# Expert gate and up weights fetched as two k-tiles by 1,024 columns in place of four by 512

### Which function is being tuned?

```python
def swiglu(h, w_gate, w_up, w_down):
    return (silu(h @ w_gate) * (h @ w_up)) @ w_down

for layer in range(2):
    x = mixer_block(x, ...)          # retention, block attention, gated MLP
    h = rmsnorm(x, ffn_norm)
    if layer == 0:
        x = x + swiglu(h, w_gate, w_up, w_down)
    else:                            # top 2 of 8 experts, softmax of the two logits
        x = x + sum(gate[e] * swiglu(h, we_gate[e], we_up[e], we_down[e]) for e in range(8))
return rmsnorm(x, final_norm)
```

### Which lines change?

The gate and up units of the expert jobs become two k-tiles by 1,024 columns, so that all rows of a job's weights but those of the last chunk are 4 KB. Gate and up are computed for two chunks together, into banks 0 and 1 (gate) and 2 and 3 (up); the seventh chunk stands alone. SiLU of a wide job takes 1,024 columns at a time. What stood in banks 2 and 3 (the gathered rows, the turned slots, half of the scatter) moves to banks 6 and 7, so the scatter goes in two phases, one token tile each, after units 2 and 5. A narrow job alternates banks 6 and 7 for the transposed pairs, and gathers the next job's rows after unit 36 in place of 20. The dense layer keeps its units.

```diff
+def job_units():
+    units = []
+    for m in range(WIDTH_UNITS + 1):
+        n = 4 if m < WIDTH_UNITS else 2
+        units += [("gate", m, h) for h in range(n)] + [("up", m, h) for h in range(n)]
+        if m:
+            chunks = (2 * m - 2, 2 * m - 1) if m < WIDTH_UNITS else range(2 * m - 2, FF_CHUNKS)
+            units += [("down", c, h) for c in chunks for h in range(2)]
+    return units
+
+WIDE_TURN_AFTER = {0: 8, 1: 11, 2: 17, 3: 20, 4: 29, 5: 32, 6: 37}
+NARROW_TURN_AFTER = {0: 9, 1: 10, 2: 17, 3: 18, 4: 29, 5: 30, 6: 37}
+PRODUCT_AT = {c: WIDE_TURN_AFTER[c - 1] + 3 if c % 2 else JOB_UP[c // 2] + 2 for c in range(FF_CHUNKS)}
+SCATTER_AFTER, SLOTS_TURN_AFTER = (2, 5), 8
+GATHER_AFTER, WIDE_GATHER_AFTER = 20, 36
+WIDE_GATHER_BANKS = (7, 3)
...
+            def job_source(i, gate, up, down):
+                kind, m, h = JOB[i]
+                parts = unit_parts(i)
                 if kind == "down":
...
+                return parts, rows_of(gate if kind == "gate" else up, h * parts * P, parts, m * 2 * BANK, UNIT // parts)
...
+                        if JOB_GATE[m] == i - 2:
+                            n = 2 * BANK if m < WIDTH_UNITS else BANK
...
+                            nc.scalar.activation(gate_s[:, 0:n], ps_all[:, 0:n], ACT.Silu).then_inc(silu_done, 1)
...
+                            for c in chunks:
+                                if m:
+                                    act.wait_ge(pair_turned, done + (c - 1))
+                                nc.scalar.activation(narrow_gate[c % 2], ps[:, c % 2, :], ACT.Copy).then_inc(gate_copied, 1)
...
+            def add_scattered(job, t):
+                dve.wait_ge(scattered, TT * job + (t - 1))
+                x_two = x_res[:, t, :].rearrange("p (h n) -> p h n", h=2)
+                v.tensor_tensor(x_two, x_two, ps[:, 6:8, :], ALU.add).then_inc(x_added, 1)
...
                 def turn_pair(c):
                     pe.wait_ge(gate_copied, done + (c + 1))
                     pe.wait_ge(up_copied, done + (c + 1))
-                    if c:
-                        pe.wait_ge(pair_ready, done + c)
+                    if c >= 2:
+                        pe.wait_ge(pair_ready, done + (c - 1))
+                    elif c:
+                        pe.wait_ge(slots_t_ready, job + 1)
                     else:
                         pe.wait_ge(x_added, TT * job)
...
+                             mm(ps[:, 6 + c % 2, a:a + NARROW], source[:, f * P:(f + 1) * P], fold, start=True, stop=True)
...
-            def scatter(job):
-                pe.wait_ge(y_ready, job)
-                for t in range(TT):
-                    for half in range(2):
-                        last = scatter_half(t, half)
-                last.then_inc(scattered, 1)
+            def scatter(job, t):
+                if t:
+                    pe.wait_ge(x_added, TT * job - 1)
+                else:
+                    pe.wait_ge(y_ready, job)
+                for half in range(2):
+                    last = scatter_half(t, half, 6 + half)
+                last.then_inc(scattered, 1)
```

More of the change, by code:

```diff
@@ L96 @@
 TRANSPOSE_AFTER = {c: LAST_UP[c + 1] for c in range(FF_CHUNKS - 1)} | {FF_CHUNKS - 1: FFN.index(("down", FF_CHUNKS - 3, 1))}
[L97 to L102, removed]
+WIDTH_UNITS = FF_CHUNKS // 2
+def job_units():
[7 more added lines that the diff above has]
+    return units
+JOB = job_units()
+JOB_GATE, JOB_UP = ({m: max(i for i, u in enumerate(JOB) if u[:2] == (kind, m)) for m in range(WIDTH_UNITS + 1)} for kind in ("gate", "up"))
+WIDE_TURN_AFTER = {0: 8, 1: 11, 2: 17, 3: 20, 4: 29, 5: 32, 6: 37}
[4 more added lines that the diff above has]
+WIDE_GATHER_BANKS = (7, 3)
+WHOLE = [JOB.index(u) for u in (("down", 2, 1), ("down", FF_CHUNKS - 1, 0), ("down", FF_CHUNKS - 1, 1))]
+NARROW_SPLIT = [i for i in range(len(JOB)) if i not in WHOLE]
+WIDE_SPLIT = list(range(len(JOB)))
 PAIR_SPLITS = len(WIDE_SPLIT) + len(NARROW_SPLIT)
@@ L172, in hybrid_trunk @@
         h_hi, h_lo = (h_all[:, :].rearrange("p (t s n) -> p s t n", t=TT, s=2)[:, s, :, :] for s in range(2))
-        h_job = sb("h_job", 2 * KT * P, F32R)
+        job_hi = sb("job_hi", KT * P, F32R)
+        with ExitStack() as wide:
+            job_lo = sb("job_lo", KT * P, F32R, stack=wide)
+        narrow_odd = sb("narrow_odd", KT * P)
         h_slot = sb("h_slot", UNIT)
-        job_hi, job_lo = (h_job[:, s * KT * P:(s + 1) * KT * P] for s in range(2))
         raw = sb("raw", RAW_SLOTS * UNIT)
@@ L277, in hybrid_trunk @@
         fold = side[:, 448:448 + NARROW]
-        narrow_gate, narrow_up = gate_s[:, 0:BANK], gate_s[:, BANK:2 * BANK]
+        narrow_gate, narrow_up = ([t[:, a:a + BANK] for t in (gate_s, narrow_odd)] for a in (0, BANK))
         narrow_silu = act_s[:, 0:BANK // 2]
@@ L316, in turned_block, with turned_activations, wide_activations, unit_parts @@
             return src, [h[:, tiles, k0 * P:k1 * P] for h in parts]
[L318 to L323, removed]
+        def turned_activations(c):
+            n = TT * BANK
+            return [act_parts[c % 2][:, h * n:(h + 1) * n] for h in range(2)]
+        def wide_activations(c):
+            return [act_parts[0][:, (2 * h + c % 2) * BANK:(2 * h + c % 2 + 1) * BANK] for h in range(2)]
+        def unit_parts(i):
+            kind, m, h = JOB[i]
+            return 4 if kind != "down" and m == WIDTH_UNITS else 2
         def narrow_activations(c):
@@ L437, in _ @@
             load_mixer_out(0)
-            load_ffn(DENSE_AT, ins["l0_w_gate"], ins["l0_w_up"], ins["l0_w_down"])
+            load_dense(DENSE_AT, ins["l0_w_gate"], ins["l0_w_up"], ins["l0_w_down"])
             load_mixer_in(1)
             load_mixer_out(1)
-            load_ffn(MOE_AT, ins["l1_we_gate"][0], ins["l1_we_up"][0], ins["l1_we_down"][0])
+            for i in range(len(JOB)):
+                load(MOE_AT + i, MOE_AT + i, UNIT, *job_source(i, ins["l1_we_gate"][0], ins["l1_we_up"][0], ins["l1_we_down"][0]))
             def load_job(job, n0, m0, own, before):
@@ L598, in mixer, with dense_pass @@
                     nc.scalar.activation(at, src, ACT.Copy).then_inc(h_hi_ready, 1)
[L600 to L606, removed]
-                for i in range(len(FFN)):
[L609 to L616, removed]
+            def dense_pass(n0):
+                for i in range(len(FFN)):
+                    if i >= AHEAD:
+                        split_hi(n0 + i)
+                    if i == 8:
                         act.wait_ge(rows_ready, 2 * TT)
                         load_gain(2)
-                    if job is not None and not has_last(job) and i == 8:
-                        act.wait_ge(logits_ready, 1)
-                        load_gain(4)
                     for c in range(FF_CHUNKS):
@@ L625, in ffn_pass, with wide_pass @@
                             if c:
-                                act.wait_ge(act_ready, passes * FF_CHUNKS + c)
-                            nc.scalar.activation(gate_s[:, 0:nt * BANK], ps_all[:, 0:nt * BANK], ACT.Silu).then_inc(silu_done, 1)
+                                act.wait_ge(act_ready, c)
+                            nc.scalar.activation(gate_s[:, :], ps_all[:, 0:TT * BANK], ACT.Silu).then_inc(silu_done, 1)
                         if TRANSPOSE_AFTER[c] == i - 3:
-                            turned(c)
-                            if c == FF_CHUNKS - 1 and job is not None:
+                            act.wait_ge(act_turned, c + 1)
+                            src = ps_all[:, turned_bank(c) * BANK:(turned_bank(c) + TT) * BANK]
+                            nc.scalar.activation(turned_activations(c)[0], src, ACT.Copy).then_inc(actt_hi_ready, 1)
+            def wide_pass(n0, passes, job):
+                for i in range(len(JOB)):
+                    if has_last(job):
+                        split_hi(MOE_AT + i, job, i, n0 + wide_reuse(i, True))
+                    elif i >= SPLIT_SLOTS:
+                        split_hi(n0 + i)
+                    if has_last(job) and i == 2:
+                        y_high(job)
+                    if not has_last(job) and i == 8:
+                        act.wait_ge(logits_ready, 1)
+                        load_gain(4)
+                    for m in range(WIDTH_UNITS + 1):
+                        if JOB_GATE[m] == i - 2:
+                            n = 2 * BANK if m < WIDTH_UNITS else BANK
+                            act.wait_ge(unit_used, n0 + (JOB_GATE[m] + 1))
+                            if m:
+                                act.wait_ge(act_ready, passes * FF_CHUNKS + 2 * m)
+                            nc.scalar.activation(gate_s[:, 0:n], ps_all[:, 0:n], ACT.Silu).then_inc(silu_done, 1)
+                    for c in range(FF_CHUNKS):
+                        if WIDE_TURN_AFTER[c] == i - 3:
+                            act.wait_ge(act_turned, passes * FF_CHUNKS + c + 1)
+                            nc.scalar.activation(wide_activations(c)[0], ps[:, 6, :], ACT.Copy).then_inc(actt_hi_ready, 1)
```

(176 more changed lines are left out.)

174 lines of the change are left out of this document (72 added, 102 removed).

### What does the profiler show before the change?

One profiled execution on the slowest core, in us unless ns is written; L12 is line 12 of the kernel. 1 busy time (PEld: TensorE's weight loads), 2 busy tenths in 40 slices (PEclk: granted clock), 3 DMA queues, 4 the chain that ended last, 5 costly groups with the idle time before them and its releaser, 6 DMA issues.

```text
span 1477.2 us, 18209 instructions
## 1 busy us (share of the span) xinstructions
PE 1394.6 (94%) x6851; PEld 1129.7 (76%) x6851; DVE 1118.7 (76%) x874; ACT 924.9 (63%) x752; POOL 22.8 (2%) x25
## 2 busy tenths in 40 slices
PE   6999999999999699998999999999999899999896
PEld 5887888888788578876778877768887677887674
DVE  4666554445566788899789889789889887989975
ACT  4454443343444557778767777777677876777874
POOL 0001000000000300000000000000000000000000
PEclk9999999999999899999999999999999999999999
DMA  9743655555554689999999999999999999999970
GB/s 365 272 140 114 215 195 176 197 181 166 173 173 142 231 272 368 359 359 379 367 391 389 358 377 368 370 388 389 368 367 362 393 364 393 385 360 359 383 278 29
DMA packets 186679, 440.08 MB, mean 298 GB/s; under 512 B 7137, under 2 KB 21473, under 8 KB 186337
## 3 DMA queue, kind: packets, MB, share of 16 engines
q1 hardware_dynamic: 185584, 435.75, 81.5%
q10 hardware_dynamic: 1008, 3.15, 0.6%
HBM read 437.82 MB, written 1.05 MB: 297 GB/s over the span
## 4 chain that ended last, share of the span: by engine, by line
PE 76%; DVE 12%; issue 6%; ACT 5%; DMA 0%; POOL 0%; POOLq 0%; DVEq 0%; ACTq 0%
PE ps_all L1225 19%; PE ps_all L1227 19%; PE ps_all L1226 19%; DVE w_lo L755 8%; ACT w_hi L512 4%; PE ps_all L1544 4%; PE ps_all L1516 3%; PE ps_all L1549 3%; PE ps_all L1527 2%; PE ps_all L1585 1%; PE ps_all L1435 1%; DVE rows_sb L766 1%; DMA x_sb<-in_x 0%; PE ps_all L1323 0%; PE ps_all L1322 0%
## 5 line engine op out<-in xcount | busy, mean ns | idle before, releaser
L755 DVE TENSOR_TENSOR w_lo<-raw,w_hi 128x2048 fp32r<-128x2048 f32 (+1 forms) x270 | 606.6, 2266 | 205.9 <-ACT w_hi L512 205.4
L512 ACT ACTIVATE w_hi<-raw 128x2048 fp32r<-128x2048 f32 (+1 forms) x270 | 508.4, 1895 | 236.2 <-PE ps_all L1227 203.5
L1225 PE MATMUL ps_all<-w_lo,h_all 128*128 128x512 f32 (+2 forms) x512 | 199.3, 389 | 9.9 <-DVE h_all L771 5.0
L1227 PE MATMUL ps_all<-w_hi,h_all 128*128 128x512 f32 (+2 forms) x512 | 196.6, 384 | 0.0
L1226 PE MATMUL ps_all<-w_hi,h_all 128*128 128x512 f32 (+2 forms) x512 | 196.4, 384 | 0.0
L1549 PE MATMUL ps_all<-w_lo,h_job 128*128 128x512 f32 x448 | 181.6, 405 | 15.0 <-DVE w_lo L755 13.9
L755 DVE TENSOR_TENSOR w_lo<-masks,w_hi 128x2048 fp32r<-128x2048 f32 x72 | 163.6, 2289 | 34.5 <-ACT w_hi L512 34.5
L1225 PE MATMUL ps_all<-w_lo,h_job 128*128 128x512 f32 x448 | 177.2, 396 | 4.2 <-DVE w_lo L755 4.1
L1549 PE MATMUL ps_all<-w_hi,h_job 128*128 128x512 f32 x448 | 175.4, 392 | 0.0
L1227 PE MATMUL ps_all<-w_hi,h_job 128*128 128x512 f32 x448 | 175.3, 391 | 0.0
L1226 PE MATMUL ps_all<-w_hi,h_job 128*128 128x512 f32 x448 | 175.1, 391 | 0.0
(11 more groups left out here) (232 smaller groups left out, 1685.9 us busy)
## 6 DMA issues: line engine op xcount, KB each, us to landing
raw<-in_l_we_gate SPq DMA_DIRECT2D x80, 1024.0 KB, 7.6
raw<-in_l_we_up SPq DMA_DIRECT2D x80, 1024.0 KB, 7.4
raw<-in_l_we_down SPq DMA_DIRECT2D x32, 1024.0 KB, 7.5
masks<-in_l_we_down SPq DMA_DIRECT2D x32, 1024.0 KB, 7.6
masks<-in_l_we_up SPq DMA_DIRECT2D x24, 1024.0 KB, 8.3
raw<-in_l_w_in SPq DMA_DIRECT2D x24, 912.0 KB, 6.6
masks<-in_l_we_gate SPq DMA_DIRECT2D x16, 1024.0 KB, 7.4
h_slot<-in_l_we_down SPq DMA_DIRECT2D x16, 1024.0 KB, 6.9
```

The costliest lines, as they stand in the source:

```text
L512: nc.scalar.activation(slot(w_hi, ring % SPLIT_SLOTS, cols), place[:, 0:cols], ACT.Copy).then_inc(hi_ready, 1)
L755: v.tensor_tensor(slot(w_lo, ring % SPLIT_SLOTS, cols), raw_place(s, job)[0][:, 0:cols], slot(w_hi, ring % SPLIT_SLOTS, cols), ALU.subtrac ...
L1225: mm(dst, a_hi, b_lo, start=start, stop=False)
L1227: return mm(dst, a_hi, b_hi, start=False, stop=stop)
```

### How long did it take before?

| | |
|---|---|
| three runs | 1476.69, 1477.88, 1479.19 us |
| the profiled execution | 1479.0 us |
| its span in the trace | 1477.2 us |
| busy: TensorE, weight loads, VectorE, ScalarE | 94%, 76%, 76%, 63% of the span |
| DMA | 440.08 MB, mean 298 GB/s |
| chain that ended last: PE, DVE, ACT, DMA | 76%, 12%, 5%, 0% of the span |

### Faster or slower?

Change in run time: +0.33%.

| | before | after |
|---|---|---|
| median of 7 runs | 1477.28 us | 1482.33 us |
| range | 1476.69 to 1479.19 | 1481.95 to 1484.54 |
| span in the trace | 1477.2 us | 1480.6 us |
| busy: PE, PEld, DVE, ACT | 94%, 76%, 76%, 63% | 94%, 76%, 76%, 62% |

The ratio is 1.0033, with a 95% interval of 1.0023 to 1.0043: the change made the kernel slower by about 5 us. The profiled execution shows 3.4 us of it, since it also reached the expert stage 1.5 us earlier (first expert matmul at 517.38 us against 518.85), by code that the change does not touch. From there on it is 4.9 us longer: 4.0 us in the narrow jobs and 0.9 us in the wide ones.

What follows compares the result with a forecast made beforehand. Arithmetic was taken to set the expert stage's pace; about 12 us won in four narrow jobs, less 4 to 8 us for bunched pairs and copies, gave 4 to 8 us less: 1472 us, range 1456 to 1487 us.

Steps and rivals of the forecast that it cites:

- Arithmetic sets the pace, and wide jobs stay as they are: Expert stage: TensorE busy 115.00 of 115 us in a wide job's window, which no feeding shortens; change there about zero.
- The 8 to 10 us of hand-over per narrow job: Narrow jobs: about 8 to 10 us per job lost between the split, the matmuls and the transposed pairs.
- The longer rows get nothing: Weight loads: units with 4-KB rows land no sooner than those with 2-KB rows, 7.5 against 7.4 us; no gain.
- About 3 us per narrow job won at its start, by the wait of the first transposed pair for the two adds: Narrow jobs: later pair and halved scatter take the wait behind two residual adds off the path; 12 us over four.
- Pairs and copies together cost 1 to 2 us per job: Narrow jobs: pairs two together, nearly 4 us of TensorE within two units, and copies delay VectorE's split; 4 to 8 us in all.
- the ring of three: Narrow jobs: VectorE's next split of 2.29 us waits for a place there, an estimated 1 to 2 us per job.
- The sum: Whole kernel: 12 us won in the narrow jobs against 4 to 8 us lost there, 4 to 8 us less.
- The prediction's strongest way to the other side: Ring stalls in narrow jobs plus TensorE held up in wide jobs: 24 us against 12 gained, about 1490 us; no own chance.
- Its second half: Wide jobs, within the strongest way to the other side: the first chunk's early product holds up TensorE; no separate size.

### Why was the prediction wrong?

The prediction was 1472 us, slightly faster; the kernel took 1482.33 us, 0.33% slower, inside the range of 1456 to 1487 us but on the other side.

**The main cause.** In a narrow job the change computes gate and up of two chunks together, so the copies of two chunks and two transposed pairs come at nearly the same time. In the trace ScalarE takes its instructions in program order: at the first such place it waited for the end of unit 11, copied two chunks and did two small steps before it rounded the next unit, and TensorE stood idle for 2.26 us. With the copies of the gate chunks put one split later, and nothing else changed, the kernel took 1475.62 us, 6.7 us less and 0.12% faster than before. With the second pair of each couple put one or two units later as well, the kernel took 1464.05 us, 0.9% faster than before. So the bunching cost 18.3 us, 4.6 us per narrow job, and hid a change that is otherwise a gain of 13 us.

**Arithmetic sets the pace, and wide jobs stay as they are: held, nearly.** In a window of a wide job TensorE is busy for 115.00 of 115 us after, as before. The 8 to 10 us of hand-over per narrow job were those of a window of 90 us, and the second narrow job is 113.8 us long in the kernel before. From first matmul to the next job's first, the first wide job is 0.65 us shorter and the other three are 0.32, 0.57 and 0.62 us longer, 0.9 us in all; why is not shown.

**The longer rows get nothing: off by a little.** With the same units fetched in two loads with rows of 2 KB the kernel took 1485.36 us, so the longer rows, or the single load, were worth about 3.0 us. The median landing of a load (7.4 us before, 7.2 us after) was the wrong row to read that from. With 2-KB rows two of the three changes from a narrow to a wide job took about 1.0 us longer, and at both ScalarE waited over 5 us ahead of the first unit, as in the kernel before; in the changed kernel it does not.

**About 3 us per narrow job won at its start, by the wait of the first transposed pair for the two adds: held, but smaller.** The split of unit 13 starts 31.07 us after the job's first matmul, against 33.49 before: 2.4 us. In the kernel before the adds and the gaps behind them take 2.41 us (1127.74 to 1130.15 us); the pair's own 1.98 us is only moved. TensorE gets 1.5 us of the lead: it starts unit 13 at 34.35 us against 35.83.

**Pairs and copies together cost 1 to 2 us per job: this is the step that failed.** The measured cost is 4.6 us per job. The prediction let VectorE's next split wait for a place in the ring of three, and gave the copies no price of their own. At the first place they stood in front of the rounding that the next split needs and put it back by 1.54 us; moving them out of the way gave 6.7 us over the four jobs, which includes what the falls of the clock behind TensorE's pause had cost. The pairs, two within 5.4 us, cost 2.9 us per job more than the same pairs with one or two more units between them (1475.62 to 1464.05 us over four jobs); whether that is because they stand apart or because the second stands later is open. At the first place the job lost all but 0.1 us of the 2.4 us it had won.

**The sum.** Four times 2.4 us won, 3.0 us won by the loads and 18.3 us lost would make 5.7 us of loss, beside 5.05 us measured. This is an estimate from terms of different runs: it leaves out the 0.9 us of the wide jobs, and not all of the 2.4 us reached TensorE, so that it comes so near is in part chance. The prediction's strongest way to the other side, doubled pairs and copies that stall the ring by 2 us in three places per narrow job (24 us), was the right one for the narrow jobs, with 18.3 us measured. Its second half, a TensorE held up in the wide jobs, is not seen in that window of a wide job.

**What was not the cause.** The gather of the next job's rows moved to the end of the narrow job. With two thirds of its matmuls left out the changed kernel took 5.6 us less and the kernel before 6.1 us less: the gather costs about as much at the old place as at the new one.

### What carries over to other kernels?

When work is taken in steps twice as large, look at what each engine has queued in its order right where the large steps end: a small copy of 0.6 us that waits for such an end also holds back what stands behind it, here the rounding that feeds the next matmul. Put what feeds the bottleneck ahead of what merely empties a buffer. Leave room between pieces of side work on TensorE, such as transposes. Here a split takes 2.29 us and its unit's matmuls 1.9 us, so by estimate TensorE catches up by about 0.4 us per unit; pieces of 1.7 us one unit apart cost 2.9 us per job more than the same pieces two or three units apart. A change can be right in all its large parts and lose on the order of a few small instructions: move one of them before giving the change up.

### What did the runs show of the hardware?

Behind a pause of TensorE of 2.26 us came a stretch at the lower clock, though the engine had been busy before it. Windows of one microsecond of the changed kernel, from its last narrow job (length, busy time and instructions of PE, PEld, DVE, ACT and POOL, PEclk, DMA, GB/s):

```profile
1390.00:1391.00 1.00, 0.18 (x1) 0.18 (x2) 1.00 (x2) 1.00 (x2) 0.00 (x0) 1.00 1.03 414
1391.00:1392.00 1.00, 1.00 (x3) 0.80 (x4) 1.00 (x2) 1.00 (x1) 0.00 (x0) 0.53 0.73 234
1392.00:1393.00 1.00, 1.00 (x4) 0.72 (x4) 1.00 (x1) 0.34 (x1) 0.00 (x0) 0.50 0.90 164
1393.00:1394.00 1.00, 1.00 (x4) 0.81 (x3) 1.00 (x2) 0.00 (x0) 0.00 (x0) 0.50 0.97 389
1394.00:1395.00 1.00, 1.00 (x5) 0.82 (x4) 1.00 (x1) 0.53 (x1) 0.00 (x0) 0.77 1.00 406
```

The granted clock is 0.50, that is 1.2 GHz, for about 3 us behind the pause, and 2.4 GHz again after it. The same pause stands in all four narrow jobs, and the clock fell in two of them; it fell in three of four with rows of 2 KB, and in three of four with the gather cut short in the changed kernel. Each fall in the changed kernel put split 18 back by about 1.0 us (47.20 and 47.07 us where it stands at 46.19 us in a job without a fall); at split 38 0.4 and 1.1 us of it were left. With the copies moved, where the pauses at that place are 0.71 and 0.96 us, it fell in no narrow job, nor did it in the kernel before, where pauses in the narrow jobs reach 1.27 us. The Trainium skill (TensorE: Matmul & The Clock Gate, "What's actually happening") says that the moment at which the clock changes is not tied to the kernel's start and varies from run to run. The runs agree in that the same pause brought a fall at two of four places in one run and at three of four in two others.

Also unexpected: a DMA share of 0.98 to 1.02 goes with anything from 370 to 401 GB/s in the windows of 115 and 90 us of a wide and a narrow job. A share near 1.0 says that loads were in flight. It does not say whether an engine waited for one: TensorE has no pause in the wide job's window at a share of 0.98.
